# Summing the squares of the latent norms: adds on VectorE, two TensorE sums a layer in place of five

## What was changed

The squares get five buffers: four in a larger `lsq`, placed behind `lstd`, and the fifth in `lsq_last`, where `lsq` began before. ScalarE no longer waits between squares. VectorE, in its iteration j = 6 and behind `split_lo` of that iteration, adds square 1 to square 0, square 3 to square 2, and square 4 to square 2. TensorE then makes two sums, one of the key-value squares and one of the query squares, each behind its add.

```diff
-    "in_evac": NT - 1, "kr": 6, "zeros": 2, "lsq": KKV + KQ, "lss": KKV + KQ, "lvar": 2, "lstd": 2, "lrstd": 2, "lnorm": KKV + KQ,
+    "in_evac": NT - 1, "kr": 6, "zeros": 2, "lsq": KKV + KQ, "lss": 2, "lsq_add": KKV + KQ - 2, "lvar": 2, "lstd": 2, "lrstd": 2, "lnorm": KKV + KQ,
...
     lr = Region(free)
-    lsq = lr.take("lsq", [P, 2, T])
+    lr.take("lsq_below", [P, 2, T])
     lstd = lr.take("lstd", [P, 2, T])
+    lsq = lr.take("lsq", [P, 4, T])
+    lsq_last = Region(free).take("lsq_last", [P, T])
+
+    def latent_square(i):
+
+        return lsq[:, i, :] if i < KKV + KQ - 1 else lsq_last[:, :]
...
                         if i == 0:
                             act.wait_ge(S("in_evac"), earlier("in_evac", layer) + 5)
-                        if i >= 2:
-                            act.wait_ge(S("lss"), earlier("lss", layer) + i - 1)
                         rows = pkv[:, i, :] if i < KKV else pq[:, i - KKV, s0:T]
-                        act.activation(lsq[:, i % 2, s0:T], rows, ACT.Square).then_inc(S("lsq"), 1)
+                        act.activation(latent_square(i)[:, s0:T], rows, ACT.Square).then_inc(S("lsq"), 1)
...
+                if j == LSS_AT:
+                    for n, (to, frm) in enumerate(((0, 1), (2, 3), (2, 4))):
+                        s0 = 0 if to == 0 else lc
+                        dve.wait_ge(S("lsq"), earlier("lsq", layer) + frm + 1)
+                        if n == 2:
+                            dve.wait_ge(S("lsq_add"), earlier("lsq_add", layer) + 2)
+                        dve.tensor_tensor(lsq[:, to, s0:T], lsq[:, to, s0:T], latent_square(frm)[:, s0:T], ALU.add).then_inc(S("lsq_add"), 1)
                 if j == LVAR_AT:
...
-                        dve.wait_ge(S("lss"), earlier("lss", layer) + (KKV, KKV + KQ)[i])
+                        dve.wait_ge(S("lss"), earlier("lss", layer) + i + 1)
...
                 if j == LSS_AT:
-                    for i in range(KKV + KQ):
-                        s0 = 0 if i < KKV else lc
-                        first, last = i in (0, KKV), i in (KKV - 1, KKV + KQ - 1)
-                        pe.wait_ge(S("lsq"), earlier("lsq", layer) + i + 1)
-                        pe.matmul(ps[6 if i < KKV else 2][:, s0:T], ones[:, :], lsq[:, i % 2, s0:T], start=first, stop=last)\
-                            .then_inc(S("lss"), 1)
+                    for i in range(2):
+                        s0 = (0, lc)[i]
+                        pe.wait_ge(S("lsq_add"), earlier("lsq_add", layer) + (1, 3)[i])
+                        pe.matmul(ps[(6, 2)[i]][:, s0:T], ones[:, :], lsq[:, 2 * i, s0:T], start=True, stop=True).then_inc(S("lss"), 1)
```

## The program it belongs to

```python
def rmsnorm(x, g):
    xf = x.astype(jnp.float32)
    y = xf * lax.rsqrt(jnp.mean(xf * xf, axis=-1, keepdims=True) + EPS)
    return (y * g.astype(jnp.float32)).astype(x.dtype)

def mla_queries(pq, g_q, w_uq):
    q = jnp.einsum('blr,rhd->blhd', rmsnorm(pq, g_q), w_uq)
...
def mla_keys_values(pkv, g_kv, w_ukv):
    kv = jnp.einsum('blr,rhd->blhd', rmsnorm(pkv, g_kv), w_ukv)
```

## Baseline

| | us |
|---|---|
| three runs | 1939.68, 1940.72, 1941.45 (median 1940.72) |
| the profiled execution | 1937.46 |
| its span in the trace | 1935.7 |
| TensorE busy | 1902.3 |
| VectorE busy | 1368.2 |
| ScalarE busy | 985.4 |
| GpSimd busy | 99.9 |
| mean granted clock of TensorE | 0.997 of full |

### Its profile

The page is one execution under the profiler, slowest core; times in us unless marked ns, Lnnn a source line. Parts: engine busy times, 40 slices in busy tenths (PEclk is TensorE's granted clock), DMA queues, the critical chain, the costliest instruction groups (busy, mean ns, idle before and its releaser), DMA issues.

```text
span 1935.7 us, 23955 instructions
## 1 busy us (share of the span) xinstructions
PE 1902.3 (98%) x9306; PEld 1525.0 (79%) x9306; DVE 1368.2 (71%) x1624; ACT 985.4 (51%) x1087; POOL 99.9 (5%) x127
## 2 busy tenths in 40 slices
PE   8999999999999999999999999999999999999997
PEld 6776666668788888878788988888888888888886
DVE  3783444477767555556454578989898989898996
ACT  4433323322432123243443377777777777777775
POOL 0160000000000001004000000000000000000000
PEclk9999999999999999999999999999999999999999
DMA  9412222354456557414334299989898999999990
GB/s 380 149 69 77 77 76 78 134 169 152 141 164 200 170 183 251 161 55 142 130 110 164 81 406 345 366 344 368 338 373 335 371 343 363 349 355 352 358 353 24
DMA packets 72834, 438.21 MB, mean 226 GB/s; under 512 B 9232, under 2 KB 10000, under 8 KB 28560
## 3 DMA queue, kind: packets, MB, share of 16 engines
q1 hardware_dynamic: 61056, 393.65, 54.1%
q0 software_dynamic: 11664, 43.00, 6.8%
HBM read 435.57 MB, written 1.05 MB: 226 GB/s over the span
## 4 chain that ended last, share of the span: by engine, by line
PE 91%; DVE 4%; ACT 3%; issue 1%; DMA 1%; SPq 0%; ACTq 0%; DVEq 0%
PE ps L1746 12%; PE ps L1747 12%; PE ps L1748 12%; PE ps L2204 8%; PE ps L2206 8%; PE ps L2205 8%; PE ps L2017 6%; PE ps L2218 4%; PE ps L2219 4%; PE ps L2224 4%; PE ps L1966 2%; PE ps L1923 2%; DVE wlo L1114 1%; PE ps L1992 1%; PE ps L1977 1%
## 5 line engine op out<-in xcount | busy, mean ns | idle before, releaser
L1548 DVE TENSOR_TENSOR elo<-estage,ehi 128x2048 fp32r<-128x2048 f32 x264 | 604.6, 2291 | 74.8 <-ACT ehi L992 74.0
L992 ACT ACTIVATE ehi<-estage 128x2048 fp32r<-128x2048 f32 x264 | 505.7, 1916 | 119.0 <-PE ps L2206 70.7
L1746 PE MATMUL ps<-h_hi,whi 128*128 128x512 f32 (+1 forms) x960 | 369.4, 385 | 10.2 <-DVE h_lo L1154 4.3
L1748 PE MATMUL ps<-h_hi,wlo 128*128 128x512 f32 (+1 forms) x960 | 344.9, 359 | 0.0
L1747 PE MATMUL ps<-h_lo,whi 128*128 128x512 f32 (+1 forms) x960 | 344.8, 359 | 0.0
L2204 PE MATMUL ps<-ehi,xg_hi 128*128 128x512 f32 x704 | 282.7, 402 | 1.0 <-DVE elo L1548 1.0
L2206 PE MATMUL ps<-ehi,xg_lo 128*128 128x512 f32 x704 | 275.4, 391 | 0.0
L2205 PE MATMUL ps<-elo,xg_hi 128*128 128x512 f32 x704 | 275.0, 391 | 0.0
L1114 DVE TENSOR_TENSOR wlo<-stage,whi 128x2048 fp32r<-128x2048 f32 x79 | 184.0, 2329 | 86.1 <-ACT whi L717 86.1
L717 ACT ACTIVATE whi<-stage 128x2048 fp32r<-128x2048 f32 x79 | 150.8, 1909 | 163.8 <-PE ps L1748 163.7
L1746 PEld LDWEIGHTS ps<-h_hi,whi 128*128 128x128 f32 x960 | 181.5, 189 | 54.1 <-issue 15.1
(11 more groups left out here) (248 smaller groups left out, 2328.3 us busy)
## 6 DMA issues: line engine op xcount, KB each, us to landing
estage<-in_moe SPq DMA_DIRECT2D x264, 1024.0 KB, 5.1
stage<-in_split SPq DMA_DIRECT2D x79, 1024.0 KB, 5.2
gw<-in_mods POOLq DMA_DIRECT2D x80, 512.0 KB, 4.0
dw<-in_direct SPq DMA_DIRECT2D x36, 512.0 KB, 3.8
mw_a<-in_early SPq DMA_DIRECT2D x8, 512.0 KB, 7.9
mw_b<-in_early SPq DMA_DIRECT2D x8, 512.0 KB, 15.4
xT<-in_x SPq DMA_DIRECT2D x4, 512.0 KB, 5.4
gw<-in_cond_rows SPq DMA_DIRECT2D x1, 1024.0 KB, 17.7
```

Source lines behind the costliest of these rows:

```text
L992: act.activation(ehi[:, w % SPLIT, :], estage[:, w % STAGE, :], ACT.Copy).then_inc(S("e_hi_done"), 1)
L1548: dve.tensor_tensor(elo[:, w % SPLIT, :], estage[:, w % STAGE, :], ehi[:, w % SPLIT, :], ALU.subtract)\
L1746: pe.matmul(out, hi, rhs_hi, start=first, stop=False)
L1748: ins = pe.matmul(out, lo, rhs_hi, start=False, stop=last)
```

## On the chip

Change in run time: +0.25%.

| | median, us | executions | ratio to the kernel before, 95% interval |
|---|---|---|---|
| kernel before | 1940.35 | 11 | |
| changed kernel | 1945.13 (1942.67 to 1946.96) | 11 | 1.0025 [1.0016, 1.0035] |
| changed kernel, second measurement | 1944.29 (1942.88 to 1945.71) | 6 | 1.0030 [1.0018, 1.0042], median before 1939.38 |

The change makes the kernel slower, by 4.8 us. The forecast was 1945.8 us, +5.1, slower with a chance of 0.61. The profiled execution of the changed kernel took 1945.84 us, its span is 1944.1, its mean granted clock 0.992 (0.997 before).

A forecast was written before the change was run, and what follows sets the result against it. TensorE, busy 98% of the span and 91% of the chain, was taken as the bound. Layer 0 +0.1 and layer 1 +3.0, plus 1.0 each for the clock, gave +5.1 on 1940.72: 1945.8 us, range 1941.9 to 1947.7.

The forecast's parts named there:

- The order of the engines: Between tiles 6 and 7, TensorE's sums wait for squares, `whi`, `wlo`, adds: tile 7 0.7 us later (layer 0), 2.9 (layer 1).
- GpSimd's contention: Layer 1: GpSimd's windows beside the adds stretch them by 0 to 2.6 us, taken as 1.0; layer 0 nothing.
- The clock: TensorE idles 2.9 us (layer 0) and 5 us (layer 1) before the sums, and its clock falls after each.
- the forecast's case: Both gaps at the sums, layers 0 and 1, lower TensorE's clock: +5.1 us in all, chance 0.52.
- The price of 1.0 us a place: One clock fall at the sums of either layer costs 0 to 1.6 us, taken as 1.0.
- 2 us is where it goes either way: TensorE's clock held after a 2.03 us gap and fell after 1.96; both new gaps at the sums are longer.
- Terms of the sums' stretches: Tile 6 to tile 7: layer 0 0.7 + 1.0 (clock); layer 1 2.9 + 1.0 (GpSimd) + 1.0 (clock).
- What comes back: The earlier weight split ends two TensorE stalls on `wlo`: 0.57 us (tile 10, layer 0), 0.88 us (tile 8, layer 1).
- The stall before tile 8: Layer 1: TensorE's stall on `wlo` before tile 8 goes, giving back 0.88 us.
- The stall before tile 10: Layer 0: TensorE's stall on `wlo` before tile 10 goes, giving back 0.57 us.
- Nothing else comes back: Layer 1: no further gain, as from tile 12 TensorE waits for VectorE's folds, whose queue moves with it.
- The base: The summed difference is added to the timed median, 1940.72 us, not to the profiled execution of 1937.46.

The follow-up runs named there:

- the two filled kernels: Changed kernel with small filler matmuls before TensorE's wait (11 and 20), 1940.81 us; with 11 and 18, GpSimd held until layer 1's third add, 1939.57 us.
- the adds first: Changed kernel with VectorE's three adds moved ahead of its weight split in iteration 6: 1932.72 us, repeated at 1932.82 us.
- five sums: Kernel before with five square buffers and no ScalarE wait between squares, no adds, all five TensorE sums kept: 1935.13 us, ratio 0.9974.
- the first profile of before: Kernel before, unaltered, profiled execution of 1937.46 us, median 1940.35 us; a second profile was taken in a later run with median 1939.36 us.
- filled too long: Changed kernel with 20 (layer 0) and 34 (layer 1) small filler matmuls ahead of TensorE's wait for the first add: 1943.57 us, ratio 1.0017.

## Looking back

### Why the prediction was right, point by point

- *The order of the engines*: right in every step. In the after profile tile 6 ends 0.88 us later than before in layer 0 and 4.04 in layer 1; with that taken off, the third add was to end at 88.1 and 893.6 and ended at 88.0 and 894.65. The difference in layer 1 is GpSimd's contention, for which I had taken 1.0 and which measures 1.3 us between the two filled kernels.
- *The clock*: the forecast's case came in all three profiles with unfilled gaps. The price of 1.0 us a place was right in size (about 1.1 in layer 0, 0.5 to 1.2 in layer 1). The ground for the falls was not: "2 us is where it goes either way" does not hold. Ahead of the first matmul of tile 0 in layer 0 TensorE waits 1.96 or 1.97 us in all 13 profiles, and the clock falls behind it in three of them. In the profile of the adds first it waits 3.38 us near the start and stays at full clock (TensorE's timeline, and busy time by stretch):

```profile
15.86 1.92 PE L1780 MATMUL ps<-mw_a,cond 128*32 128x512 f32 x16 [3.38 <-DMA mw_a<-in_early]
```
```profile
12.00:16.00 4.00, 0.62 (x9) 0.43 (x11) 1.38 (x2) 2.52 (x3) 0.00 (x0) 1.00 1.06 391
16.00:19.00 3.00, 3.00 (x28) 1.56 (x22) 0.00 (x0) 0.00 (x0) 0.00 (x0) 1.00 1.03 419
```

  And in the norms (below) the clock falls though no wait in the 15 us ahead is longer than 0.62 us. So the length of the wait alone does not decide. That the clock falls at both sums is shown, six times in six; that it had to, by the rows of before, was not.
- *Terms of the sums' stretches*: forecast +1.7 and +4.9 (0.7 + 1.0, and 2.9 + 1.0 + 1.0), measured +1.82 and +4.48.
- *What comes back*: the stall before tile 8 was right (0.88). The stall before tile 10 was read as 0.57; that was one execution's value, and another one has 1.64. "Nothing else comes back" was wrong: I took the folds' wait to move with VectorE's queue, but the wait of TensorE for the last fold, ahead of the second half of the Fourier branch's channel transform, is gone (timelines of TensorE, the kernel before and then the changed one). The stretch of the folds is 0.82 us shorter with five sums and in every kernel with the adds behind the split; with the adds ahead of it, it stays at 169.31.

```profile
916.41 1.13 PE L1872 MATMUL ps<-dft_c,pf 128*128 128x128 f32 x8 [0.58 <-DVE pf L1303]
...
922.44 1.95 PE L1881 MATMUL ps<-dft_c,pf 128*128 128x128 f32 x16
```

  Ahead of that fold VectorE's last weight split takes 2.28 us in place of 2.83 and its scaling of the three query tiles 1.27 in place of 1.74. GpSimd's windows fall elsewhere in time in the two kernels, which is the likely reason; no run tests it by itself.
- *The base*: I added the sum to the median because the profiled execution lay 3.3 us under it. That was right for a reason that I had not given: its clock had fallen only once ahead of the tail, its mean was 0.997, and 59 of 87 executions of the kernel before have 0.996 or less.

So the local sum, +4.0 us with the first profile of before and +3.0 with the second, is below the medians' +4.8 and the forecast +5.1. Two misses (stall 10, folds) pulled down. In the two executions profiled first the other 4.3 us (above) more than made up for them; what did so in the medians is open. So the mechanism was right, and that 5.1 lies so near 4.8 is in part luck.

**What stays open.** The changed kernel shows a granted clock of 0.992 to 0.994 in its 11 executions, the kernel before 0.992 to 0.998. Two falls at the sums don't explain all of that. The profile of the changed kernel also has falls in the norms' stretches, which the two profiles of before do not (changed kernel, by stretch):

```profile
484.00:486.50 2.50, 2.50 (x8) 1.49 (x7) 0.91 (x2) 0.12 (x1) 0.00 (x0) 0.50 0.00 0
856.00:858.50 2.50, 2.50 (x8) 1.49 (x7) 0.91 (x2) 0.13 (x1) 0.00 (x0) 0.50 0.00 0
```

Of its second profile and the nine of the other variants, eight have one or both of these, and the kernel that was filled too long has both without a fall at the sums, so they need none there. They price a fall once more: from the last matmul of tile 13 of layer 0 to the last of tile 6 of layer 1 the four profiles without a fall in the norms take 761.0 to 761.1 us, the six with one 761.5 to 762.0, the three with two 762.4 to 762.9.

From the last gate matmul to the last matmul of all, the three profiles with falls at the sums take 846.2 to 846.7 us, the other ten 844.5 to 845.8. In none of the 13 does the clock fall there before the very end. That last fall begins 4.6 to 5.9 us ahead of the last matmul in the three and 1.0 to 3.7 us in the other ten, so the longer stretch goes with an earlier fall at its end. Why it comes earlier, and whether a fall at one place makes others likelier, is not settled.

Nor is it why the adds first gain 7.2 and 6.6 us in the medians, where the places in the table give 3.9 to 5.8. Two profiles of the kernel before are too few for it: up to the last matmul of tile 6 of layer 0, ahead of all that differs, one takes 83.6 us and the other 88.7, and the other eleven profiles 82.4 to 84.5.

### What to carry to other kernels

An add that replaces a matmul is priced by the queue it is put in: with the three adds behind a weight split this kernel is 4.8 us slower than before, with the same three adds ahead of the split 7 us faster. Most of those 7 us are the buffers', since five sums with the same buffers are 4.8 us faster too; putting adds in place of three sums gains some 2 us ahead of the split and costs almost 10 behind it. Before a sum is moved to another engine, write down what stands before it on that engine and what that in turn waits for. And look for a time in which that engine idles already: moving work ahead of everything only moves the wait to whoever was next.

### What the runs showed of the hardware that I had not expected

The time of one and the same program follows the granted clock. In 87 executions of the kernel before, those with a mean clock of 0.998 took 1936.5 us on average (9 of them), 0.995 took 1940.6 (30), 0.992 took 1945.2 (3): 1.4 us for each 0.001. So a single profile, here one with 0.997, can lie some us beside the median without anything in the program being different, and a change of a few us is judged by several executions, or by stretches that have no fall in them.
